# The squares of a squared-ReLU MLP issued on GpSimd instead of VectorE, in one transformer layer on 8 cores

### What is the reference?

```python
def reference(x, mem, ...):            # x (8, 2048, 1024) float32
    h = rmsnorm(x, g_mix_pre)
    proj = h @ w_in
    y_fox = forgetting_attention(fq, fk, fv, f_logit)        # 8 heads of 64, causal
    y_chk = chunked_relpos_attention(cq, ck, cv, rel_bias)   # 8 heads of 64, banded
    y = concatenate([rmsnorm(y_fox, g_fox_out), rmsnorm(y_chk, g_chk_out)])
    x = x + rmsnorm(y @ w_out, g_mix_post)
    h = rmsnorm(x, g_mem_pre)
    x = x + rmsnorm(memory_cross_attention(h, rmsnorm(mem), ...), g_mem_post)
    h = rmsnorm(x, g_ff_pre)
    y = jnp.square(jax.nn.relu(h @ w_ff1)) @ w_ff2           # hidden 4096
    x = x + rmsnorm(y, g_ff_post)
    return x
```

### What was edited?

The function `f1` moves from VectorE's program to GpSimd's, and its semaphore is renamed from `dv_f1` to `po_f1`. GpSimd no longer walks the list of loads alone: it walks SEQ, issues each load once the position behind the event that frees its buffer is reached, and squares where it comes to an `f1` unit. The list of loads keeps its order. Shapes, types and the ring of two `f32p` buffers stay.

```diff
-            signal("dv_f1", u[1:])
+            signal("po_f1", u[1:])
             sits(u, ("ac_rl", u[1:]))
-            holds("ff", 2, u, ("dv_f1", u[1:]))
+            holds("ff", 2, u, ("po_f1", u[1:]))
...
-    loads = [x[2:] for x in sorted(loads)]
+    loads.sort()
...
-            pe.wait_ge(s["dv_f1"], n["dv_f1", (I, kg * 8 + 7)])
+            pe.wait_ge(s["po_f1"], n["po_f1", (I, kg * 8 + 7)])
...
-        def f1(u):
-            _, I, f = u
-            rl = f32p[tmp_of[u]]
-            dve.wait_ge(s["ac_rl"], n["ac_rl", u[1:]])
-            eng.tensor_tensor(out=arena[:, f, :], in0=rl[:], in1=rl[:], op=ALU.mult).then_inc(s["dv_f1"], 1)
...
-        for key, end in T["loads"]:
+
+        def load(key, end):
             if end is not None:
                 pool.wait_ge(s[end[0]], n[end])
...
+        def f1(u):
+            _, I, f = u
+            rl = f32p[tmp_of[u]]
+            pool.wait_ge(s["ac_rl"], n["ac_rl", u[1:]])
+            eng.tensor_tensor(out=arena[:, f, :], in0=rl[:], in1=rl[:], op=ALU.mult).then_inc(s["po_f1"], 1)
+
+
+        ready = list(T["loads"])
+        for here, u in enumerate(SEQ):
+            while ready and ready[0][0] < here:
+                load(*ready.pop(0)[2:])
+            if u[0] == "f1":
+                f1(u)
```

More of the change, by code:

```diff
@@ L1226, in dve_program @@
         parts = dict(ones=ones, xb=xb, tr=tr, e01=e01, kk=evac, vv=evac, pj=evac, q=evac, fg=fg, cs=cs, bi=bi, sa=sa, nm=nm, gd=gd, op=op, ob=ob, mp=mp,
-                     f1=f1, f2=f2, fo=fo)
+                     f2=f2, fo=fo)
         for u in SEQ:
```

### Where does the old version spend its time?

How to read it: one execution, slowest core, us unless ns; L and a number is a source line. 1 busy time by engine, 2 the same in 40 slices (tenths; PEclk the granted TensorE clock), 3 DMA queues, 4 the chain that set the end, 5 groups by cost and what they waited for, 6 DMA issues and landing times.

```text
span 1253.4 us, 18715 instructions; the slowest of 8 cores (1238.6 to 1253.4 us)
## 1 busy us (share of the span) xinstructions
PE 1096.4 (87%) x5444; PEld 518.9 (41%) x5552; DVE 578.8 (46%) x1159; ACT 648.9 (52%) x1415; POOL 107.4 (9%) x126
## 2 busy tenths in 40 slices
PE   2988889878989996897799999889888989989996
PEld 1543434334444442443344444434334434444442
DVE  4556565556552213637455301454465426265302
ACT  2455675766653443566566355565766624243301
POOL 1000001000001100000000101001000011011100
PEclk9999999989999998999799999999989989999998
DMA  9946979466758998882558877889276699979991
GB/s 196 185 53 107 156 105 165 56 93 102 101 69 112 113 113 160 179 124 28 104 97 119 123 108 100 165 155 132 35 155 103 99 166 158 161 105 210 160 132 67
DMA packets 142737, 152.55 MB, mean 122 GB/s; under 512 B 22704, under 2 KB 134576, under 8 KB 142512
## 3 DMA queue, kind: packets, MB, share of 16 engines
q0 software_dynamic: 126880, 117.46, 69.1%
q1 hardware_dynamic: 14288, 33.58, 8.9%
q10 hardware_dynamic: 1472, 0.30, 0.2%
HBM read 260.40 MB, written 8.39 MB: 214 GB/s over the span
## 4 chain that ended last, share of the span: by engine, by line
PE 65%; ACT 12%; issue 9%; DVE 7%; DMA 6%; ACTq 1%; DVEq 0%; POOL 0%; POOLq 0%
PE bank L638 64%; DMA wsl<-w_out 3%; ACT pt L903 2%; ACT arena L848 2%; PE bank L648 2%; DMA cv<-w_out 2%; DMA gcol<-g_mix_pre 1%; ACT junk L934 1%; DVE xres L1180 1%; ACT rd L911 1%; ACT rd L910 1%; DVE pt L1136 1%; DVE arena L1035 1%; ACT rd L913 1%; ACT arena L903 1%
## 5 line engine op out<-in xcount | busy, mean ns | idle before, releaser
L638 PE MATMUL bank<-actT,wsl 128*128 128x512 bf16 x1281 | 311.0, 389 | 6.8 <-DVE cv L1084 3.6
L903 ACT ACTIVATE pt<-bank,biasI 128x512 bf16<-128x512 f32 (+3 forms) x288 | 166.9, 630 | 122.5 <-PE bank L638 119.7
L638 PE MATMUL bank<-wsl,arena 128*128 128x512 bf16 x856 | 202.8, 383 | 1.3
L638 PEld LDWEIGHTS bank<-actT,wsl 128*128 128x128 bf16 x1312 | 128.6, 100 | 153.8 <-issue 20.2
L638 PE MATMUL bank<-wsl,actT 128*128 128x512 bf16 x657 | 160.5, 389 | 14.3 <-DMA wsl<-w_out 10.2
L1196 DVE TENSOR_TENSOR arena<-f32p 128x512 bf16<-128x512 f32 x128 | 87.6, 691 | 108.6 <-ACT f32p L967 108.6
L638 PEld LDWEIGHTS bank<-wsl,arena 128*128 128x128 bf16 x880 | 86.6, 99 | 103.0 <-issue 4.8
L967 ACT ACTIVATE f32p<-bank 128x512 f32<-128x512 f32 x128 | 75.8, 597 | 98.2 <-PE bank L638 96.5
L638 PEld LDWEIGHTS bank<-wsl,actT 128*128 128x128 bf16 x672 | 65.6, 100 | 90.9 <-issue 22.6
L903 ACT ACTIVATE pt<-bank,cch 128x512 bf16<-128x512 f32 (+1 forms) x192 | 90.4, 524 | 20.8 <-PE bank L638 20.8
L638 PE MATMUL bank<-pt,fv 128*128 128x512 bf16 (+3 forms) x286 | 81.7, 357 | 15.3 <-DVE pt L1136 11.0
(11 more groups left out here) (159 smaller groups left out, 1234.8 us busy)
## 6 DMA issues: line engine op xcount, KB each, us to landing
wsl<-w_ff POOLq DMA_DIRECT2D x52, 1024.0 KB, 11.5
wsl<-w_in POOLq DMA_DIRECT2D x15, 1024.0 KB, 11.8
arena<-x SPq DMA_DIRECT2D x16, 512.0 KB, 9.4
wsl<-w_mo POOLq DMA_DIRECT2D x7, 1024.0 KB, 11.8
xres<-x SPq DMA_DIRECT2D x12, 512.0 KB, 12.6
wsl<-w_out POOLq DMA_DIRECT2D x6, 1024.0 KB, 12.5
wsl<-w_mq POOLq DMA_DIRECT2D x6, 1024.0 KB, 15.4
out<-xres SPq DMA_DIRECT2D x12, 512.0 KB, 8.0
```

The lines of the kernel that those rows point to most:

```text
L638: inst = eng.matmul(out, lhsT=l, rhs=r, start=(first and i == 0), stop=(last and i == len(pairs) - 1))
L903: eng.activation(out=pt_of(u)[:, n0:n1], in_=bank_of(u)[:, n0:n1], func=AF.Exp, bias=bias, scale=1.0).then_inc(s["ac_ex"], 1)
```

### What were the times without the change?

| what | number |
|---|---|
| time, median of 3 runs (range) | 1266.2 us (1249.7 to 1267.35) |
| the profiled execution's own time, and span of its slowest core | 1255.02 us, 1253.4 us |
| busy: TensorE matmul, ScalarE, VectorE, GpSimd | 87%, 52%, 46%, 9% |
| chain that ended last: TensorE, ScalarE, issue, VectorE, DMA | 65%, 12%, 9%, 7%, 6% |
| `f1` stretches, woven with attention (first to last of 32 tiles lies within) | 270 to 400, 600 to 705, 895 to 1003 us |
| `f1` stretch of the last block, alone | about 1130 to 1190 us |
| 1150 to 1200 us: TensorE, VectorE, ScalarE, GpSimd busy | 49.74, 15.28, 13.13, 6.13 us (7 loads) |

### What was expected?

With TensorE 87% busy, its waits behind squares were taken to count: 8 to 12 us saved, 6 us counted as returning, GpSimd keeping up. The sum was 1266 less 6, or 1260 us, between 1242 and 1278 us 8 times in 10.

### What happened to the run time?

Run time went up by 1.6%.

The kernel after took 1277.95 us in the median of five runs (lowest 1268.59); the ratio to before is 1.0163, 95% interval 1.0108 to 1.0219: slower, by between one and just over two per cent. Runs in which the cores of one die had a lower clock (one of the five, 1378.75 us) are left out of every ratio, though not of the medians. The profiled execution took 1268.59 us, and its slowest core's span is 1267.0 us (1253.4 before). It is the fastest of the five, 13.6 us above the profiled one before, so the traces show about two thirds of the loss. VectorE is busy for 534.8 us (578.8), GpSimd 241.9 (107.4).

The account below looks back on a forecast made before the run.

Parts of the forecast that it names:

- The gain from freeing VectorE: Three woven MLP stretches: of TensorE's 25.0 us of waits for masks, a third to a half should go, 8 to 12 us.
- the sum: Whole kernel: waits saved, less the part that returns, with GpSimd keeping up; 1266 less 6, or 1260 us.
- Part of it returns: Woven stretches: 6 us of the saved waits come back, as ScalarE's exponentials stand right behind the masks.
- GpSimd keeps up: Last block: 1.75 us a hidden tile less 0.22 us for loads leaves 1.53 us; a square was estimated at 1.36 us.
- The slower rival that I named: Squares of 2.3 us: last block 25 us slower, woven stretches some 10 us, so 1301 us; slower by over 2% had 0.11.
- The estimate from the Trainium skill's ratio of 1.96: A GpSimd square, scaled from VectorE's 0.69 us by the two-input ratio, takes 1.36 us.
- the 2% held likeliest: Whole kernel: a time within 2% of before, chance 0.83; faster by over 2% had 0.06, slower 0.11.

### Why was the prediction wrong in direction?

**The main cause.** While a square ran on GpSimd, VectorE's attention masks did not finish. A mask is a VectorE product with both inputs in SBUF, and TensorE waits for it. With the squares on GpSimd a mask of 0.22 us took 0.46 us on average in the third woven MLP stretch (the 32 hidden tiles of the third block, among the attention of the fourth; core 3) and 1.08 us at most on that core; every lengthened mask, 560 on the eight cores, ended 0.08 to 0.16 us after a square. TensorE's waits there rose from 4.4 to 8.5 us and its granted clock fell from 1.00 to 0.94, so that the same matmuls were busy for 79.5 us instead of 73.9. The two make 4.1 + 5.6 = 9.7 us, and the stretch grew by just that, 79.5 to 89.2 us (medians of eight cores). The clock alone gives about the same for the matmuls: 0.06 of 89.2 us is 5.4 us. With this one stretch's squares put back on VectorE the kernel took 1.0021 of before; with all on GpSimd 1.0163.

**The gain from freeing VectorE: right in sum, partly by luck.** The prediction had 8 to 12 us of TensorE's waits for masks go once no square stood ahead of them. With the squares left out altogether the kernel was 11 us faster (0.9912). But the waits for masks fell by only 4.9 us in the three woven stretches (7.0 to 3.7, 6.3 to 4.6, 4.4 to 4.5); in the second, the granted clock rose from 0.95 or 0.96 to 0.98 besides, and where the rest comes from is not shown. The place was misjudged too: I spread the gain over all three stretches, and the third had next to nothing to give (79.3 against 79.5 us).

**The step that failed: what a square on GpSimd does to VectorE's masks stood in the sum at nothing, without a reason.** The sum took the gain and gave part of it back for one cause alone ("Part of it returns, as ScalarE's exponentials stand right behind the masks; I count 6 us"). In fact the squares on GpSimd cost the masks as much as the queue had cost them, or more: in the first two stretches the waits stayed (7.0 to 6.8 us, 6.3 to 6.8 us), and in the third they nearly doubled. Without any squares the kernel took 0.9912 of before and with them on GpSimd 1.0163; the difference, about 31 us, is the term that was missing. That GpSimd need only run for this is shown by the kernel before with a product of the same shape added on GpSimd that no other engine waits for: 1.0318, or 40 us, in which VectorE's own squares, lengthened from 0.69 to 0.94 us, may have a part. Of the 6 us to be given back nothing showed: without squares the gain stayed at 11. The Trainium skill ("GPSIMD Engine Reference", "Specifications") says that GpSimd's SBUF interfaces are shared with VectorE and that there is contention with VectorE instructions that have two SBUF inputs. The traces agree, 0.22 us against up to 1.08 us; the prediction drew on the page only for a square's price.

**GpSimd keeps up: right.** I allowed 1.53 us for a square in the last block; it took 1.05, and that stretch stayed at 51.2 us (51.0 before). The slower rival that I named, squares of 2.3 us, did not occur: it got slower by another road. The estimate from the Trainium skill's ratio of 1.96 ("GPSIMD Engine Reference", "Elementwise — side-by-side cycle accounting") was 1.36 us (0.69 x 1.96 is 1.35); the measured ratio is 1.05/0.69 = 1.52, and the measurement decides.

**The time.** 1277.95 us lies at the very edge of the range of 1242 to 1278, and that is luck: the range was laid around 1266 us, and 13 more runs of the kernel before have a median of 1256.85. The forecast was 6 us down, and by the ratio the kernel went 20 us up. 1.0163 is within the 2% held likeliest, but its interval reaches to 1.0219.

**What stays open.** The clock's share, 5.6 us, is seen in the traces: on core 3 the level fell three times in the third stretch, each time right after TensorE had stood waiting for held-up masks, and the third stretch of every kernel with fewer waits kept 1.00 in the median. No run kept those waits and held the clock up. The sum of the waits does not settle the clock: the first stretch kept 0.98 with 6.8 us of waits, and in the kernel with the added product it had a median of 0.98 even with 14.6 us. Open too are the 6 to 7 us between the loss in the profiled executions (13.6 us) and the loss by the ratio (20 us): the slowest core of the execution of 1284.45 us had a mean clock of 0.94, against 0.96 in the profiled one, and no trace shows why.

### What carries over to other kernels?

Before moving elementwise work to an idle GpSimd, list VectorE's operations with two SBUF inputs that run at the same time and have a consumer on the path: here each could be held up for a whole GpSimd instruction. Move work to stretches where VectorE has no such operation (the last block here took its 32 squares on GpSimd with no loss), or keep each GpSimd instruction short (with a copy of 0.62 us in the square's place the third stretch took 81.0 us instead of 89.2, in one run). Compare the mean duration of instructions that the change did not touch: in the first stretch masks went from 0.22 to 0.38 us (core 3) while TensorE's waits stayed at 7 us, so contention showed there and not in the waits.

### What did the runs show of the hardware that was not expected?

- A held-up mask waits for the whole GpSimd instruction: a mask of 0.22 us lasted up to 1.08 us beside a square of 1.05 us, and up to 0.64 us on the slowest core beside a one-input copy of 0.62 us, and each ended 0.07 to 0.16 us after the GpSimd instruction did.
- Loads that GpSimd issues held up no mask: 144 masks that met only such a load (0.9 us) lasted 0.21 to 0.29 us as before.
- It goes both ways: beside VectorE's squares a GpSimd product lasted 1.34 us in the mean, 1.03 at the shortest, and the squares 0.94 us instead of 0.69.
- VectorE operations that read one input from PSUM were not held up: 0.68 us for 64x512 before and after (8 of them met a square on the eight cores), and 1.22 us for 128x1024 (L1046, 40 met one). Nor was one that scales a 128x1024 tile by a column (L1035, a single full SBUF input, 8 met a square on core 3): 0.75 us.
- Waits cost more than their length here: after 942 to 946 us, of which TensorE worked 1.57 us, its clock was at 1.2 GHz, and over the third stretch 4.1 us more of waits went with 5.6 us more of matmul time.
